# Second feed-forward's first layer with weights at rest and tokens streaming; merge gates by tanh

## The diff under test

The chunks ff1_1 to ff1_7 are computed by a new routine, `turned_products`. For each row block it takes the four 128-column tiles of the weights as stationary operands, and the tokens stream: the high weights against 512 columns (the 256 tokens' high parts and, beside them, their low parts), the low weights against the 256 high parts. The result lies features by tokens, in four banks (a "quad"), each with the high-part product and the low weights' product in its left half and the low-part product in its right half. For that `uT` holds high and low parts side by side. ScalarE copies the right half out (`copy_right`), VectorE adds the left half, and does relu and square in one instruction (`turned_relu_squared`); both then split the result straight from `xn` (`hidden2_high_part`, `hidden2_low_part`). ff1_0 stays in the old form and is still turned, its relu and square are now VectorE's. The ada slabs 10 and 11 move from ff1 to ff2: slice 10 into ff2_0, slice 11 into ff2_1. The gates become sigmoid(z) = (1 + tanh(z/2))/2: the tanh is applied as the gate inputs leave PSUM, VectorE gates branch_a straight from PSUM (`first_gated`), ScalarE's copies of branch_a, the sigmoids and GpSimd's products are gone, and the factor of one half goes into the addition of w_out's result to x.

```diff
@@ -157,6 +157,7 @@
...
+        quads = [banks[0:2] + banks[4:6], banks[2:4] + banks[6:8]]
@@ -166,8 +167,8 @@
...
-        uT_h = sb("uT_high", [P, KD, T], F32R)
-        uT_l = sb("uT_low", [P, KD, T], F32R)
+        uT = sb("uT", [P, KD, 2, T], F32R)
+        uT_h, uT_l = uT[:, :, 0, :], uT[:, :, 1, :]
@@ -348,9 +350,10 @@
...
-            W.split(f"ff1_{i}", io["w_ff1_2"][0], i * BANK, BANK, before=with_ada(10 + i // 2, i % 2) if i < 4 else None)
+            W.split(f"ff1_{i}", io["w_ff1_2"][0], i * BANK, BANK)
         for i in range(2):
-            W.split(f"ff2_{i}", io["w_ff2_2"][0], i * BANK, BANK)
+            W.split(f"ff2_{i}", io["w_ff2_2"][0], i * BANK, BANK,
+                    before={**with_ada(10 + i, 0, 4), **with_ada(10 + i, 1, 12)})
@@ -480,6 +486,35 @@
...
+            def turned_products(name, in_hl, inputs, quad):
...
+                for u in W.chunks[name]:
+                    if u["opens"]:
+                        for m in range(4):
+                            fill((name, m), quad[m])
+                    pe.wait_ge(unit_low, u["index"] + 1)
+                    w_at = u["index"] % SPLIT_UNITS
+                    for j in range(u["kn"]):
+                        k = u["k0"] + j
+                        inputs(k // 4)
+                        ends = u["closes"] and j == u["kn"] - 1
+                        for m in range(4):
+                            cols = slice(j * u["n"] + m * P, j * u["n"] + (m + 1) * P)
+                            te.matmul(quad[m].ap[:, :], high[:, w_at, cols], in_hl[:, k, :, :], start=u["opens"] and j == 0,
+                                      stop=ends, skip_group_check=True)
+                            last = te.matmul(quad[m].ap[:, 0:T], low[:, w_at, cols], in_hl[:, k, 0, :], start=False, stop=ends,
+                                             skip_group_check=True)
+                    last.then_inc(steps, 1)
+                    n_steps[0] += 1
...
+                    if u["closes"]:
...
+                    yield
@@ -1003,39 +1038,42 @@
...
-            def turn_hidden2(i, t):
...
+            def ffn2_turned(g):
+                for t in range(NT):
+                    taken(("ffn2", t, g))
...
+            def turn_hidden2(t):
+                pe.wait_ge(hidden2_made, t + 1)
+                turn_rows(("hid2", t), xn, t, 0)
...
+            chunk = products("ff1_0", uT_h, uT_l, ffn2_inputs, pairs[0])
+            advance(chunk, 3)
+            turn_ffn2(1, 0)
+            advance(chunk, 1)
+            turn_ffn2(1, 1)
+            finish(chunk)
+            for i in range(1, N_FF1):
+                chunk = turned_products(f"ff1_{i}", uT, ffn2_turned, quads[i % 2])
+                if i == 1:
                     advance(chunk, 1)
-                    turn_ffn2(1, 1)
+                    turn_hidden2(0)
+                    advance(chunk, 1)
+                    turn_hidden2(1)
+                finish(chunk)
...
+            def hidden2_inputs(g, t):
+                if g == 0:
+                    taken(("hid2", t))
                 else:
...
+                    pe.wait_ge(hidden2_low, 2 * g)
+
+            for h in range(2):
+                chunk = products(f"ff2_{h}", hid2_h, hid2_l, hidden2_inputs, pairs[h])
+                advance(chunk, 18)
+                ada_sum(10 + h)
                 finish(chunk)
@@ -1048,6 +1086,12 @@
...
+        def turned_walk(name, each):
...
+            for u in W.chunks[name]:
+                each()
+                yield
@@ -1241,22 +1285,18 @@
...
-                            sc.activation(mg[:, t, half(i)], fills[key].ap[:, :], ACT.Copy,
-                                          scale=rms_x[t]).then_inc(fills[key].emptied, 1)
+                            act.wait_ge(half_scales, t + 1)
+                            sc.activation(mg[:, t, half(i)], fills[key].ap[:, :], ACT.Tanh,
+                                          scale=half_rms_x[t]).then_inc(fills[key].emptied, 1)
...
-                            key = (f"branch_a{i}", t)
-                            full(key)
-                            sc.activation(xn[:, t, half(i)], fills[key].ap[:, :], ACT.Copy).then_inc(fills[key].emptied, 1)
@@ -1311,21 +1351,7 @@
...
-            def merge_sigmoids(i, t):
-                for b in range(2):
...
-                    sc.activation(gate, gate, ACT.Sigmoid).then_inc(sigmoids, 1)
...
+            finish(walk("branch_b0", highs))
@@ -1628,51 +1654,58 @@
...
+            def copy_right(i):
+                for m in range(4):
+                    full((f"ff1_{i}", m))
+                    if i >= 3 and m % 2 == 0:
+                        act.wait_ge(hidden2_low, 2 * (i - 2) + m // 2 - 1)
+                    sc.activation(xn[:, i % 2, m * T:(m + 1) * T], fills[f"ff1_{i}", m].ap[:, T:2 * T],
+                                  ACT.Copy).then_inc(right_copied, 1)
+
+            def hidden2_high_part(i, b):
+                at = 4 * i + 2 * b
+                act.wait_ge(hidden2_made, 2 * i + b + 1)
+                sc.activation(hid2_h[:, at:at + 2, :].rearrange("p k t -> p (k t)"), xn[:, i % 2, half(b)],
+                              ACT.Copy).then_inc(hidden2_high, 1)
...
+            for i in range(1, N_FF1):
+                chunk = turned_walk(f"ff1_{i}", highs)
+                for b in range(2):
                     advance(chunk, 1)
...
+                    if i == 1:
+                        split_hidden2(b)
+                    else:
+                        hidden2_high_part(i - 1, b)
                 finish(chunk)
...
+                copy_right(i)
...
             chunk = walk("ff2_0", highs)
...
+            for b in range(2):
+                advance(chunk, 1)
+                hidden2_high_part(N_FF1 - 1, b)
+            advance(chunk, 16)
+            act.wait_ge(x_added, 12)
+            ada_copy(10, row_d)
+            advance(chunk, 10)
...
             chunk = walk("ff2_1", highs)
...
+            advance(chunk, 18)
+            ada_copy(11, row_d)
+            advance(chunk, 10)
@@ -1770,6 +1803,8 @@
...
+            for t in range(NT):
+                v.tensor_scalar(half_rms_x[t], rms_x[t], 0.5, None, ALU.mult).then_inc(half_scales, 1)
@@ -1878,6 +1913,14 @@
...
+            def first_gated(i, t):
...
+                f = fills[f"branch_a{i}", t]
+                full((f"branch_a{i}", t))
+                taken((f"mg{i}", t))
+                v.scalar_tensor_tensor(xn[:, t, half(i)], mg[:, t, half(i)], 1.0, f.ap[:, :], ALU.add,
+                                       ALU.mult).then_inc(f.emptied, 1)
@@ -1890,6 +1933,8 @@
...
+                        if n % 2 == 1:
+                            first_gated(i, n // 2)
@@ -1967,10 +2012,10 @@
...
-                dve.wait_ge(sigmoids, 2 * (NT * i + t + 1))
-                v.tensor_tensor(gate, f.ap[:, :], gate, ALU.mult).then_inc(f.emptied, 1)
+                taken((f"mg{2 + i}", t))
+                v.scalar_tensor_tensor(gate, gate, 1.0, f.ap[:, :], ALU.add, ALU.mult).then_inc(f.emptied, 1)
...
-                dve.wait_ge(xa_gated, NT * i + t + 1)
+                taken((f"branch_a{i}", t))
@@ -2007,14 +2052,11 @@
...
-                add_to_x("w_out", h, t, NT * h + t + 1)
+                full((f"w_out{h}", t))
+                v.scalar_tensor_tensor(x[:, t, half(h)], fills[f"w_out{h}", t].ap[:, :], 0.5, x[:, t, half(h)],
+                                       ALU.mult, ALU.add).then_inc(x_added, 1)
+                dve.wait_ge(x_added, NT * h + t + 1)
@@ -2403,38 +2448,58 @@
...
+            def relu_squared(t):
...
+                f = fills["ff1_0", t]
+                full(("ff1_0", t))
+                v.tensor_scalar(xn[:, t, half(0)], f.ap[:, :], 0.0, None, ALU.max).then_inc(f.emptied, 1)
+                taken(("ff1_0", t))
+                y = xn[:, t, half(0)]
+                v.tensor_tensor(y, y, y, ALU.mult).then_inc(hidden2_made, 1)
...
+            def turned_relu_squared(i):
...
+                for m in range(4):
+                    f = fills[f"ff1_{i}", m]
+                    y = xn[:, i % 2, m * T:(m + 1) * T]
+                    dve.wait_ge(right_copied, 4 * (i - 1) + m + 1)
+                    v.tensor_tensor(y, f.ap[:, 0:T], y, ALU.add).then_inc(f.emptied, 1)
+                for b in range(2):
+                    for m in (2 * b, 2 * b + 1):
+                        taken((f"ff1_{i}", m))
+                    y = xn[:, i % 2, half(b)]
+                    v.scalar_tensor_tensor(y, y, 0.0, y, ALU.max, ALU.mult).then_inc(hidden2_made, 1)
...
+            def hidden2_low_part(i, b):
+                at = 4 * i + 2 * b
+                flat = lambda a: a[:, at:at + 2, :].rearrange("p k t -> p (k t)")
+                dve.wait_ge(hidden2_made, 2 * i + b + 1)
+                dve.wait_ge(hidden2_high, 2 * (i - 1) + b + 1)
+                v.tensor_tensor(flat(hid2_l), xn[:, i % 2, half(b)], flat(hid2_h).bitcast(F32), ALU.subtract).then_inc(hidden2_low, 1)
...
+            relu_squared(0)
+            finish(chunk)
```

(29 more changed lines are left out.)

151 lines of the change are left out of this document (33 added, 118 removed).

## The computation

```python
mg = jax.nn.sigmoid(mgate.astype(jnp.float32)).reshape(B, S, 2, D_MODEL).astype(u.dtype)
return (mg[:, :, 0] * y_a + mg[:, :, 1] * y_b) @ w_out
...
h = h + hybrid_mixer(u, ...)
```

```python
a = jnp.square(jax.nn.relu(jnp.einsum('bsd,df->bsf', h, w_ff1[l])))
x = x + gt2[:, None, :] * jnp.einsum('bsf,fd->bsd', a, w_ff2[l])
return _rmsnorm(x, g_final)
```

## The kernel as it stood

| | us |
|---|---|
| median of 3 runs | 764.8 (761.24 to 764.82) |
| the profiled execution: its own time | 764.68 |
| the profiled execution: span from first to last instruction | 763.4 |
| PE busy / DVE busy / ACT busy / POOL busy | 715.3 / 502.7 / 375.1 / 90.1 |

### One profiled run, no edit

How to read it: one execution, slowest core, us unless ns; L and a number is a source line. 1 busy time by engine, 2 the same in 40 slices (tenths; PEclk the granted TensorE clock), 3 DMA queues, 4 the chain that set the end, 5 groups by cost and what they waited for, 6 DMA issues and landing times.

```text
span 763.4 us, 9078 instructions
## 1 busy us (share of the span) xinstructions
PE 715.3 (94%) x3487; PEld 582.7 (76%) x3487; DVE 502.7 (66%) x746; ACT 375.1 (49%) x610; POOL 90.1 (12%) x120
## 2 busy tenths in 40 slices
PE   4899999999989999999999978998888999999996
PEld 3787877777867878888988757796667888888885
DVE  5664665656488787777677585765688756445535
ACT  4554555456745445354545435454444645534531
POOL 2442000200131100000000020001103122100000
PEclk9999999999999999999999999999999999999999
DMA  9858632233327687794867758464343884455511
GB/s 325 289 197 292 213 119 67 107 110 111 107 82 275 238 316 276 251 325 155 282 220 263 244 139 295 133 219 155 110 137 136 306 304 162 170 213 168 171 54 56
DMA packets 78715, 148.71 MB, mean 195 GB/s; under 512 B 3284, under 2 KB 13824, under 8 KB 78544
## 3 DMA queue, kind: packets, MB, share of 16 engines
q1 hardware_dynamic: 76464, 142.85, 54.0%
q0 software_dynamic: 1776, 4.58, 2.2%
q10 hardware_dynamic: 432, 0.70, 0.3%
HBM read 147.07 MB, written 1.05 MB: 194 GB/s over the span
## 4 chain that ended last, share of the span: by engine, by line
PE 74%; DVE 13%; ACT 6%; issue 4%; POOL 2%; DMA 1%; SPq 0%; DVEq 0%; ACTq 0%; POOLq 0%
PE bank L472 21%; PE bank L474 21%; PE bank L473 21%; DVE weights_low L1702 5%; PE bank L495 4%; ACT weights_high L1072 3%; PE bank L657 1%; DMA raw_weights<-in_w_in 1%; PE bank L692 1%; PE bank L762 1%; DVE uT_low L1723 1%; POOL stat L2484 1%; PE bank L659 1%; POOL merge_gates L2539 1%; DVE ada_acc L1998 1%
## 5 line engine op out<-in xcount | busy, mean ns | idle before, releaser
L1702 DVE TENSOR_TENSOR weights_low<-raw_weights,weights_high 128x1024 fp32r<-128x1024 f32 (+4 forms) x222 | 258.8, 1181 | 163.3 <-ACT weights_high L1072 160.7
L1072 ACT ACTIVATE weights_high<-raw_weights 128x1024 fp32r<-128x1024 f32 (+4 forms) x222 | 224.3, 1021 | 148.2 <-PE bank L474 140.8
L472 PE MATMUL bank<-weights_high,uT_high 128*128 128x512 f32 (+4 forms) x672 | 269.3, 401 | 12.9 <-DVE uT_low L1723 6.2
L474 PE MATMUL bank<-weights_low,uT_high 128*128 128x512 f32 (+4 forms) x672 | 256.9, 382 | 0.0
L473 PE MATMUL bank<-weights_high,uT_low 128*128 128x512 f32 (+4 forms) x672 | 256.3, 381 | 0.0
L472 PEld LDWEIGHTS bank<-weights_high,uT_high 128*128 128x128 f32 x672 | 128.3, 191 | 40.0 <-issue 10.9
L474 PEld LDWEIGHTS bank<-weights_low,uT_high 128*128 128x128 f32 x672 | 127.8, 190 | 24.2
L473 PEld LDWEIGHTS bank<-weights_high,uT_low 128*128 128x128 f32 x672 | 128.4, 191 | 21.9 <-issue 2.2
L472 PE MATMUL bank<-weights_high,hidden_high 128*128 128x512 f32 x216 | 85.4, 395 | 0.4 <-DVE weights_low L1702 0.4
L474 PE MATMUL bank<-weights_low,hidden_high 128*128 128x512 f32 x216 | 84.2, 390 | 0.0
L473 PE MATMUL bank<-weights_high,hidden_low 128*128 128x512 f32 x216 | 84.1, 389 | 0.0
(11 more groups left out here) (257 smaller groups left out, 586.8 us busy)
## 6 DMA issues: line engine op xcount, KB each, us to landing
raw_weights<-in_w_ff SPq DMA_DIRECT2D x32, 1024.0 KB, 5.4
raw_weights<-in_w_in SPq DMA_DIRECT2D x24, 1024.0 KB, 6.7
raw_weights<-in_w_ada SPq DMA_DIRECT2D x24, 1024.0 KB, 7.4
raw_weights<-in_w_gate SPq DMA_DIRECT2D x10, 1024.0 KB, 5.5
raw_weights<-in_w_up SPq DMA_DIRECT2D x10, 1024.0 KB, 5.4
raw_weights<-in_w_down SPq DMA_DIRECT2D x10, 1024.0 KB, 5.4
raw_weights<-in_w_out SPq DMA_DIRECT2D x8, 1024.0 KB, 5.2
raw_weights<-in_w_in SPq DMA_DIRECT2D x4, 528.0 KB, 6.0
```

Source lines behind the costliest of these rows:

```text
L472: te.matmul(dst, xh, wh, start=u["opens"] and j == 0, stop=False)
L474: last = te.matmul(dst, xh, wl, start=False, stop=u["closes"] and j == u["kn"] - 1)
L1072: sc.activation(high[:, at, 0:u["kn"] * u["n"]].rearrange("p (k n) -> p k n", k=u["kn"]), W.view(u["slab"])[:, u["at"]:u["at"] + u["kn"], ...
L1702: v.tensor_tensor(l, W.view(u["slab"])[:, u["at"]:u["at"] + u["kn"], :], h.bitcast(F32), ALU.subtract).then_inc(unit_low, 1)
```

## A guess before measuring

TensorE, busy 94% of the span, was taken as the bound. From 764.7 us: -6.8 (turns) +1.5 (turned products) -0.3 (ff1_0) +1.3 (ada slabs) -1.2 (merge) = 759.2 us, own range 757.3 to 761.0.

## On the chip

The kernel now needs 0.75% less time.

The changed kernel took 758.94 us (median of 6 runs, 756.78 to 760.36), the kernel before 764.81 beside it (761.24 to 765.62): a ratio of 0.9925 with an interval of 0.9909 to 0.9941, or 5.7 us less (4.5 to 7.0). Timed once more beside other runs of the kernel before, it gave 0.9948 (0.9935 to 0.9960). The forecast was 759.2.

A forecast was written before the change was run, and what follows sets the result against it.

The forecast's parts named there:

- Turns: Hidden tiles in ff1 to ff2: sixteen turns become two, fourteen saved at 0.485 us on TensorE's queue, -6.8 us.
- Turned products: Seven turned ff1 chunks: 56 row blocks at 1.387 instead of 1.360 us, +1.5 us; bounds 3 us less, 16 more.
- Rival (c): Turned products: weight loads show beside 224 matmuls of 256 columns, 15.9 us come back, 775 us; chance 0.04.
- Who fills in behind: Turned chunks: VectorE busy 9.5 of 11.1 us, banks free some 4 us after a chunk's end; cost 0.
- Rival (d): Turned chunks: VectorE becomes the bound at 12.5 instead of 9.5 us a chunk, 769.0 us; chance 0.04.
- ff1_0: First ff1 chunk: four ada rows leave VectorE's queue, one ahead of a split TensorE idled 0.26 us for; -0.3 us.
- ada slabs: ff2_0: ada rows delay a slab's slot and VectorE's low parts, TensorE waits mostly at the sum; +1.3 us, bounds 0 to 3.3.
- Merge: Branch_b0 to w_out0: table load, sigmoids and GpSimd products go, VectorE becomes the bound; -1.2 us, bounds 0 to -3.2.
- first stall: Merge: TensorE's 1.64 us idle for a merged tile vanishes, its tile ready at 213.3, wanted at 213.9.
- wait for the bank: Merge, branch_b0's second tile: TensorE wants bank 1 at 205.90, free at 206.5 after `first_gated`; waits 0.6 us.
- Tables: ScalarE in attention: tanh shares the exp's table set, so no table load comes between them.
- Rival (e): Attention: tanh and exp in different tables, up to 16 loads of 1.28 us, half reaching the path, 769 us; chance 0.03.

The follow-up runs named there:

- the feed-forward alone: Kernel before with only the turned chunks and the ada slabs in ff2, merge left with sigmoids; 762.07 us, ratio 0.9952; run again 760.66 us.
- The experiment with the earlier rows: Changed kernel with VectorE's eight ada rows of slice 10 two steps sooner in ff2_0's queue; 757.27 us, ratio 0.9895 to the kernel before.
- four low parts more: Changed kernel with all four of VectorE's low parts in each turned chunk made twice; 770.18 us.
- the wide matmuls first: Changed kernel with each row block's four 512-column matmuls ahead of its four 256-column ones; 761.04 us, ratio 0.9940 to the kernel before.

## Review

### Why the prediction was right

The total was right, and most steps with it, but two terms were mis-sized, with opposite signs.

*Turns.* No turned tile in ff1_2 to ff2_0; with the turned products at 0.3466 a pair the feed-forward alone came to 4.26 and 4.10 us less, the forecast's 4.3. The 0.485 us a turn, worked out from distances of chunks and not from listed durations, is borne out by that sum. (The prediction laid the turns of the earlier trace rows into ff1_6 to ff2_0 and took ff1 and ff2 for the windows of the earlier trace rows; in the trace ff1 runs from 567.86 to 668.5, and those turns lie in ff1_5 to ff1_7. Two turns a chunk hold there too, so no term changes.)

*Turned products: mis-sized.* +1.5 us was reckoned; in the changed kernel it is +1.5 and another 1.4 (80.00 against 78.62 us). "I take 0.120, since in rows 5 each matmul already has its own load" holds in the feed-forward alone, from the second turn in ff1_1 on. In the whole change a pair costs 6.6 ns more, close to what I took and well inside my bounds of 3 us less and 16 more. That uniform streams give the price of an alternating one was the step that failed; why the stream falls into the slow pace stays open. Rival (c) is out: a load that showed would have cost 71 ns a matmul.

The Trainium skill, "TensorE: Matmul & The Clock Gate", section "LDWEIGHTS (loading the stationary operand)", made 12 us of the 112 loads more, an estimate from a load's 128 columns over 1.2 GHz. By the distances, all that the turned form adds is 1.5 us in the one and 2.9 in the other program, so the trace disagrees: a load hides behind the matmul ahead of it, though it takes the same rows.

*Who fills in behind.* Groups of the kernel after; busy us, mean ns:

```profile
L2466 DVE TENSOR_TENSOR xn<-bank,xn 128x256 f32<-128x256 f32 x28 | 9.9, 413 | 0.0
L2481 DVE TENSOR_TENSOR hidden_low<-xn,hidden_high 128x512 fp32r<-128x512 f32 x14 | 9.5, 684 | 0.2 <-ACT hidden_high L1671 0.2
L2471 DVE SCALAR_TENSOR_TENSOR xn<-xn 128x512 f32<-128x512 f32 x14 | 9.0, 681 | 0.0
...
L1665 ACT ACTIVATE xn<-bank 128x256 f32<-128x256 f32 x28 | 8.3, 381 | 0.0
```

With four low parts at 1.22 a chunk takes (9.9 + 9.5 + 9.0)/7 + 4.9 = 9.0 us of VectorE, against 9.5. In ff1_2 the additions end at 597.26, 3.9 us after ff1_1's last product (next start 593.41), as counted. Rival (d) was too near the mark: 13.3 us a chunk cost 10.2 us, 3.9 of them in ff1_1 and in part by the clock, not 7 x 2.0 = 14, since a lead is eaten first, and 10.2 us a chunk cost nothing.

*ff1_0.* The wait of 0.26 us in the earlier trace rows is gone, and the chunk took 15.42 us instead of 15.91: 0.5 less where 0.3 was reckoned.

*ada slabs.* From the start of ff2_0: row 10,3 done at 13.6 (forecast 13.7), slab landed 18.7 (19.1), low part done 21.0 (21.4), TensorE at the sum 24.7 (24.6), row 10,7 done 25.9 (25.7); wait 1.34 (1.3). The transfer, taken at 5.4 us, landed 5.05 after its slot came free. The experiment with the earlier rows shows that the slot made the slab late; how much of the wait was the slab and how much row 10,7's place behind three low parts, it doesn't show.

*Merge: mis-sized.* Forecast 1.2 us, measured 2.26 and 2.23. The first stall of 1.64 is gone, as reckoned. The wait for the bank is 0.30 instead of 0.6, the one before w_out0's third unit 1.21 instead of 1.7: my queue of estimated durations was too long for VectorE, whose split there ends at 220.41, or 219.6 without the 0.84 by which this trace is late, and not at 220.6. And one wait I didn't see: in the trace of before, TensorE idles 0.33 us at 197.21 for a ScalarE copy that stood behind a branch_a copy (L1259, 0.58); with the copies gone it doesn't. 1.64 + 0.33 + 0.37 - 0.30 = 2.04; 0.2 of the 2.24 by which that product came earlier are left over.

*Tables.* Rival (e) is out. The Trainium skill, "ScalarE: Activation LUTs", section "Table sets: the hidden batching unit", has tanh and exp in one set, and the trace agrees: no load from 33.4 to 248.4 us.

Together: the products 1.4 us dearer, the merge 1.0 better. That the median came out 0.3 from the forecast is luck, more than the steps deserve.

### What to carry to other kernels

When TensorE is full, price every edit by the distance between its starts in a stream of the same kind, not by listed durations, and find a helper's cost as the difference of two such streams. Two uniform streams don't give the price of an alternating one: look for a trace that alternates. A moved load or row is priced by the slot that it frees: follow it to the transfer that waits for the slot, and then put the row earlier. An off-path engine becomes the bound only after its lead is spent, so count chunks, not one chunk's balance.

### What was not expected of the hardware

**Two paces for one queue.** TensorE's queue, row by row, is the same in the changed kernel and in the feed-forward alone, and the granted clock is 1.00 in both; in ff1_2 to ff1_7 a pair took 0.3533 us in the one (twice) and in five variants of it with other queues on VectorE, ScalarE or GpSimd or other semaphores, 0.3466 in both executions of the other. The two agree, at the slow pace, up to the second turn in ff1_1, and part there. With four low parts more the changed kernel itself has both paces, each from one break of the stream to the next. So the same instructions can run at either pace, by how the stream goes on behind a break, and an alternating stream keeps what it got there: 1.4 us here. What decides at the break stays open: numbers of semaphores, the length of VectorE's program and short instructions on ScalarE and GpSimd were tried, and none was aimed at the break itself.

**The same work, 2.9 us apart.** From the turn that ends the merge's stretch (245.25 us in the changed kernel) to the turn ahead of ff1 no kernel here changes the work, and it took 318.75, 318.76 and 318.76 us in three traces (the changed kernel, twice, and the earlier ada rows), 319.36 in the kernel before, and from 318.2 to 321.1 in all fourteen. In the four traces above 320.1 the granted clock stands at its lower level in three places of that stretch, in the others in one or two. The windows of 440 to 565 us go with it (the third last figure is the granted clock); first the changed kernel run again, then the one with the wide matmuls first:

```profile
440.00:470.00 30.00, 26.94 (x133) 22.32 (x134) 22.02 (x35) 11.19 (x18) 2.45 (x7) 0.90 0.71 245
470.00:500.00 30.00, 26.63 (x144) 21.97 (x144) 20.07 (x39) 17.18 (x28) 0.00 (x0) 1.00 0.59 201
500.00:565.00 65.00, 57.83 (x310) 47.93 (x309) 44.90 (x96) 31.80 (x63) 7.07 (x9) 1.00 0.39 135
```

```profile
440.00:470.00 30.00, 26.20 (x135) 21.95 (x136) 22.44 (x36) 11.20 (x18) 2.56 (x7) 0.94 0.72 251
470.00:500.00 30.00, 26.78 (x135) 21.84 (x134) 19.25 (x34) 16.69 (x27) 0.00 (x0) 0.94 0.55 188
500.00:565.00 65.00, 59.26 (x313) 49.38 (x311) 43.06 (x96) 30.99 (x63) 7.07 (x9) 0.97 0.40 138
```

Where the clock, 2.4 GHz at 1.00, spends some of the time at its lower level of 1.2 GHz differs from execution to execution, in a stage in which TensorE idles again and again for 1 to 2.7 us. An effect of 1 us is therefore read from the stage that it lies in, and not from one execution's whole time.
